# Three unread TensorE products after each of picks 54 to 60 of an eight-core encoder layer

## Chip, cores and metric

The kernel runs on the 8 NeuronCores of one Trainium2 chip, one launch, the same program on every core. No core talks to another: each holds 64 of the 512 tokens. The metric is the device time in microseconds of the slowest of the 8 cores.

## The reference, cut to what matters

One layer of an encoder with float32 data: three branches (neighbourhood attention, pooling, attention over a memory) are gated and summed into `h`, then comes a feed-forward part that picks experts. The change lies in this last part:

```python
def chunk(hb):                                   # 64 tokens of the normed h
    q = (hb @ w_q).reshape(B, T, PEER_HEADS, 2, PEER_QDIM // 2)
    s = jnp.einsum('bthpd,hpnd->bthpn', q, sub_keys).astype(jnp.float32)
    s1, i1 = lax.top_k(s[..., 0, :], PEER_TOPK)
    s2, i2 = lax.top_k(s[..., 1, :], PEER_TOPK)
    ...
    top_s, pos = lax.top_k(cand, PEER_TOPK)
    eidx = jnp.take_along_axis(cidx, pos, axis=-1)
    g = jax.nn.softmax(top_s, axis=-1)
    u_sel = u[eidx]
    v_sel = v[eidx]
    a = jax.nn.gelu(jnp.einsum('btd,bthkd->bthk', hb, u_sel).astype(jnp.float32), approximate=False)
    return jnp.einsum('bthk,bthkd->btd', (g * a).astype(hb.dtype), v_sel)
```

There are 8 heads with 16 experts each for every token, out of 16384 experts. `u` and `v` have rows of 1024 numbers.

## The kernel before, in words

A core holds its 64 tokens twice over the 128 partitions: one copy for heads 0 to 3, one for heads 4 to 7. So a *pick* is one expert for each of 128 (token, head group) pairs, and there are `PICKS` = 64 of them, 16 for each of four `SLOTS`. The program is written engine by engine by hand, with semaphores between the engines.

The first part (the branches, `h`, the expert queries and scores) streams 23 weight blocks through a ring of six buffers. Then come the picks. Each goes through five engines in order:

- GpSimd (`run_gpsimd`, L670 to L683) issues an indirect DMA at L681 that gathers 128 rows of `uv` into a gather buffer; a row holds the expert's row of `u` and its row of `v`, 8 KB together. There are `NUV` = 12 gather buffers, so the gather of pick j waits until pick j - 12 has been summed (`rows_used`, L677).
- VectorE (`dot`, L929) waits for the gather and forms the dot product of the `u` half with the normed token.
- ScalarE (L603) takes the gelu of it.
- VectorE (`row_weights`, L937) writes the selection matrix, 128 x 64 numbers in one of `NSEL` = 4 buffers `select`; it holds gelu times softmax share. It first waits until pick j - 4 has been summed (L936).
- TensorE (L431 to L440) waits for `row_weights` and adds select.T @ v-half to bank 7, with one product for each 512 columns, L438. The two products write partitions 0 to 63 and 64 to 127 of the bank, each with 64 columns of the array, and run side by side. The last of the two counts up `rows_used`.

VectorE works in program order: the weights of pick j - 1 come behind the dot product of pick j, but at the end (L954 to L963) it runs dot 62, weights 61, weights 62, dot 63, weights 63. When all 64 picks are summed, L967 adds bank 7 to `h`, and SyncE stores the result (L130).

A float32 product appears in the trace as two MATMUL records. So a pick is 4 records, and a product of full width, 128 rows by 128 columns by 512, is 2 records. Bank 6 is read last by VectorE at L948, before the picks begin. TensorE elsewhere runs unread products too: `warm` (L206) at the start of the program and ahead of the expert part.

Of the kernel before, what the change touches and what calls it, by code (L numbers as in the profile page):

```python
# [20 lines left out]
P = 128  # L21
D = 1024
# [20 lines left out]
PICKS = SLOTS * TOPK  # L43
HALF = 512
# [20 lines left out]
EARLY = 2  # L65
NEXT = 2
NSEL = 4

CONSTS = [("ident", P), ("iota", TOPK), ("mask", HALO),
          ("inv_count", 4 * T), ("mix_g", KD), ("mem_g", KD), ("ffn_g", KD),  # L70
# [20 lines left out]
def gather_buffer(mem, j):  # L91

    return mem["ring"][:, last_weights(j) % RING, (j % 2) * 2 * D:(j % 2 + 1) * 2 * D]
# [41 lines left out]
def run_tensor(pe, sem, mem):  # L135
    bank, ident = mem["bank"], mem["ident"]
# [178 lines left out]
    for m in range(4):  # L315
        e, j = divmod(m, 2)
        rows = slice(e * T, (e + 1) * T)
# [3 lines left out]
                         start=False, stop=True)  # L321
# [39 lines left out]
    for e in range(2):  # L361
# [3 lines left out]
        for j in range(KW):  # L365
            if e == 0 and j % 2 == 0:
                pe.wait_ge(sem["mT_ready"], j // 2 + 1)
            for c in range(2):
                last = pe.matmul(bank[3][c * T:(c + 1) * T, :], mem["mT"][:, 2 * j + e, :], w[:, j, c * HALF:(c + 1) * HALF],  # L369
                                 start=False, stop=(e == 1 and j == KW - 1))  # L370
# [60 lines left out]
    for j in range(PICKS):  # L431
        pe.wait_ge(sem["row_weights"], j + 1)
        if j == 0:

            pe.wait_ge(sem["h_roots"], 1)
        rows = gather_buffer(mem, j)
        for half in range(2):
            last = pe.matmul(bank[7][half * T:(half + 1) * T, :], mem["select"][:, j % NSEL, :],  # L438
                             rows[:, D + half * HALF:D + (half + 1) * HALF], start=(j == 0), stop=(j == PICKS - 1))
        last.then_inc(sem["rows_used"], 1)  # L440

# [243 lines left out]
def run_vector(dve, sem, mem):  # L687
# [244 lines left out]
    def row_weights(j):  # L932

        dve.wait_ge(sem["gelus"], j + 1)
        if j >= NSEL:
            dve.wait_ge(sem["rows_used"], j - NSEL + 1)  # L936
        dve.tensor_scalar(mem["select"][:, j % NSEL, :], mem["both_halves"][:, 0:T], mem["gelu"][:, j:j + 1],  # L937
                          mem["share"][:, j:j + 1], ALU.mult, ALU.mult).then_inc(sem["row_weights"], 1)
# [31 lines left out]
def build(nc, io):  # L970
# [78 lines left out]
    def tiny(name, shape, dtype=F32):  # L1049
        at(small[0], name, shape, dtype)  # L1050
        small[0] += 32 * -(-int(np.prod(shape[1:])) // 8) / KB
# [24 lines left out]
    tiny("expert", [P, PICKS], U32)  # L1076
    tiny("select", [P, NSEL, T])
    assert small[0] <= 207.5, small[0]

    with nc.Block() as block:  # L1080
        @block.sync
        def _(sp):
            run_sync(sp, sem, mem, io)

        @block.tensor
        def _(pe):
            run_tensor(pe, sem, mem)

        @block.scalar
        def _(act):  # L1090
            run_scalar(act, sem, mem)

        @block.gpsimd
        def _(pool):
            run_gpsimd(pool, sem, mem, io)

        @block.vector
        def _(dve):
            run_vector(dve, sem, mem)
# [95 lines left out]
```

## Time and profile before

| | us |
|---|---|
| median of 3 runs (366.21 to 367.16) | 366.4 |
| the profiled execution | 367.18 |
| its span, first to last instruction, core 3 (slowest) | 365.4 |
| spans of the other cores | 362.2 to 365.0 |
| TensorE busy, core 3 | 265.4 (73%) |
| VectorE busy, core 3 | 166.7 (46%) |
| indirect gathers: bytes, share of the 16 DMA engines' span | 67.11 MB, 54.2% |
| weight loads and the rest: bytes, share | 50.28 MB, 41.5% |

How to read it: the span is what the trace covers, and the profiled execution's own time is 1.8 us longer. The profile page cuts the span of the slowest core into 40 slices of 9.1 us. The granted clock of TensorE is a share of 2.4 GHz: 1.0 is 2.4 GHz and 0.5 is 1.2 GHz, and a number between them means that it changed within the stretch. Times in rows are microseconds from the span's start. A group of MATMUL rows ends when its last result is out, so it reaches a little past the start of the next group.

### The profile page before, as it was taken

What the parts mean: (1) busy time and instruction counts of PE and PEld (TensorE: products, weight loads), DVE (VectorE), ACT (ScalarE), POOL (GpSimd) and SP (SyncE); (2) the same over time, 40 slices, a digit from 0 to 9 for tenths busy, and PEclk for the clock granted to TensorE, in tenths of its full rate; (3) what the DMA queues carried; (4) which work ended last, traced back from release to release, by engine and by line L of the source; (5) the groups of instructions that cost most, each with busy time, mean ns of one, the idle gap of its engine ahead of it and who ended that gap; (6) DMA issues with size and microseconds to landing.
All of it is one profiled execution on the core that took longest, in us unless ns stands there. A gap on an engine that the chain in (4) does not pass through costs nothing.

```text
span 365.4 us, 3057 instructions; the slowest of 8 cores (362.2 to 365.4 us)
## 1 busy us (share of the span) xinstructions
PE 265.4 (73%) x1080; PEld 96.6 (26%) x1080; DVE 166.7 (46%) x452; ACT 56.7 (16%) x147; POOL 102.3 (28%) x124
## 2 busy tenths in 40 slices
PE   5899889999999998647666662756633665666565
PEld 2445444465434336424110010200100100100001
DVE  1322133332000311997744459845579645544443
ACT  3124101151032001112100030100300001300000
POOL 1699100000000000653734331264420643340000
PEclk9899999999999999967955555585565855555556
DMA  7999999999999999999999999999999999999970
GB/s 184 312 321 334 323 325 348 341 335 337 340 330 344 339 343 335 332 330 331 340 325 346 337 345 338 320 344 334 340 338 335 325 327 343 339 340 337 336 267 31
DMA packets 13530, 117.57 MB, mean 322 GB/s; under 512 B 1510, under 2 KB 1510, under 8 KB 2028
## 3 DMA queue, kind: packets, MB, share of 16 engines
q0 software_dynamic: 9216, 67.11, 54.2%
q1 hardware_dynamic: 4300, 50.28, 41.5%
q8 instruction: 8, 0.13, 0.2%
q14 instruction: 6, 0.05, 0.1%
HBM read 117.13 MB, written 0.26 MB: 321 GB/s over the span
## 4 chain that ended last, share of the span: by engine, by line
DMA 49%; PE 33%; DVE 7%; issue 4%; POOL 4%; SPq 1%; ACT 0%; POOLq 0%; DVEq 0%
DMA ring<-in_uv,expert 39%; DMA ring<-in_w 10%; PE bank L203 8%; PE bank L187 6%; PE bank L438 6%; PE bank L154 4%; POOL ring L681 3%; PE bank L369 2%; PE bank L144 1%; PE bank L390 1%; PE bank L277 1%; PE bank L193 1%; DVE memnT L702 1%; DVE eq L865 1%; DVE eq L869 1%
## 5 line engine op out<-in xcount | busy, mean ns | idle before, releaser
L438 PE MATMUL bank<-ring,select 128*64 128x512 f32 x256 | 111.2, 984 | 78.5 <-DVE select L937 78.5
L929 DVE CUSTOM_DVE_ANT_0 ring<-ring,hn 128x1024 f32<-128x1024 f32 x64 | 78.3, 1224 | 69.5 <-DMA ring<-in_uv,expert 69.4
L681 POOL DMA_INDIRECT ring<-in_uv,expert x64 | 74.3, 1161 | 104.8 <-PE bank L438 90.5
L438 PEld LDWEIGHTS bank<-ring,select 128*64 128x64 f32 x256 | 19.3, 193 | 168.9 <-DVE select L937 163.3
L603 ACT ACTIVATE gelu<-dot 128x1 f32<-128x1 f32 x64 | 12.9, 203 | 164.5 <-DVE dot L929 164.5
L655 POOL CAST early_number<-where 128x4 f32<-128x4 uint32 x1 | 0.2, 189 | 109.5 <-DVE early_first L894 109.5
L203 PE MATMUL bank<-ring,memnT 128*128 128x512 f32 x64 | 28.4, 597 | 1.0 <-DVE memnT L702 1.0
L187 PE MATMUL bank<-ring,xs 128*64 128x512 f32 x96 | 21.9, 599 | 1.4 <-DMA ring<-in_w 1.3
L937 DVE TENSOR_SCALAR select<-both_halves,gelu,share 128x64 f32<-128x64 f32 x64 | 20.5, 321 | 2.2 <-ACT gelu L603 2.1
L390 PE MATMUL bank<-ring,hgT 128*64 128x256 f32 x128 | 17.8, 439 | 2.8 <-DMA ring<-in_w 2.2
L203 PEld LDWEIGHTS bank<-ring,memnT 128*128 128x128 f32 x64 | 11.9, 190 | 15.2 <-issue 13.8
L172 PE MATMUL bank<-ring,xnT 128*128 128x512 f32 x32 | 14.4, 602 | 0.0
L390 PEld LDWEIGHTS bank<-ring,hgT 128*64 128x64 f32 x128 | 11.1, 160 | 8.4 <-issue 3.8
L644 POOL TENSOR_TENSOR pooled<-wsum,consts 128x64 f32<-128x64 f32 x32 | 10.2, 356 | 0.3
L187 PEld LDWEIGHTS bank<-ring,xs 128*64 128x64 f32 x96 | 6.4, 136 | 13.9 <-issue 12.0
L451 ACT ACTIVATE sq<-bank 128x512 f32<-128x512 f32 (+1 forms) x6 | 2.9, 491 | 41.0 <-PE bank L203 20.8
L172 PEld LDWEIGHTS bank<-ring,xnT 128*128 128x128 f32 x32 | 6.3, 199 | 8.2 <-issue 7.7
L209 PE MATMUL bank<-qz 128*128 128x512 f32 x10 | 7.2, 872 | 1.3 <-POOL qz L608 1.3
L824 DVE COPY xprobT<-bank 128x512 f32<-128x512 f32 x1 | 0.7, 692 | 15.1 <-PE bank L144 15.1
L369 PE MATMUL bank<-ring,mT 128*64 128x512 f32 x32 | 7.2, 598 | 0.3 <-ACT mT L454 0.3
L176 PE MATMUL bank<-ring,xnT 128*64 128x256 f32 x64 | 7.3, 382 | 0.0
L154 PE MATMUL bank<-ring,xs 128*64 128x256 f32 x64 | 7.3, 381 | 0.0
(199 smaller groups left out, 232.9 us busy)
## 6 DMA issues: line engine op xcount, KB each, us to landing
ring<-in_w SPq DMA_DIRECT2D x21, 2048.0 KB, 27.0
ring<-in_w SPq DMA_DIRECT2D x2, 1024.0 KB, 12.8
mem<-in_mem SPq DMA_DIRECT2D x1, 1024.0 KB, 22.6
keysT<-in_keysT SPq DMA_DIRECT2D x1, 1024.0 KB, 32.5
ring<-in_uv,expert POOLq DMA_INDIRECT x64, 29.9
xh<-in_xh SPq DMA_DIRECT2D x1, 768.0 KB, 6.8
bias<-in_bias SPq DMA_DIRECT2D x1, 384.0 KB, 29.4
consts<-in_consts SPq DMA_DIRECT2D x1, 312.0 KB, 7.8
```

The costliest lines, as they stand in the source:

```text
L154: last = pe.matmul(out[e * T:(e + 1) * T], tokens(k), w[:, k, cols], start=(k == 0), stop=(k == rows - 1))
L172: last = pe.matmul(whole[:], xnT[:, k, 0:P], w[:, k, :], start=(k == 0), stop=(k == KD - 1))
L187: last = pe.matmul(bank[7][e * T:(e + 1) * T, :], mem["xs"][:, KW * part + kk, :], w[:, kk, e * HALF:(e + 1) * HALF], start=(part == 0 and ...
L203: last = pe.matmul(out[:], memnT[:, k, c * P:(c + 1) * P], w[:, k, :], start=(k == 0), stop=(k == KD - 1))
L369: last = pe.matmul(bank[3][c * T:(c + 1) * T, :], mem["mT"][:, 2 * j + e, :], w[:, j, c * HALF:(c + 1) * HALF], start=False, stop=(e == 1 ...
L390: last = pe.matmul(bank[s % 2][e * T:(e + 1) * T, 0:QUART], mem["hgT"][:, 2 * j + half, :], w[:, half * KW + j, e * QUART:(e + 1) * QUART] ...
L438: last = pe.matmul(bank[7][half * T:(half + 1) * T, :], mem["select"][:, j % NSEL, :], rows[:, D + half * HALF:D + (half + 1) * HALF], sta ...
L603: act.activation(mem["gelu"][:, j:j + 1], mem["dot"][:, j:j + 1], ACT.Gelu).then_inc(sem["gelus"], 1)
L644: ins = pool.tensor_tensor(out[:, k, :].rearrange("p (r c) -> p r c", c=OWN), src[:, rows, own], mem["inv_count"][:, g, :].rearrange("p (r ...
L681: pool.indirect_dma_start(out=gather_buffer(mem, j), out_offset=None, in_=io["uv"], in_offset=bass.IndirectOffsetOnAxis(ap=mem["expert"][: ...
L929: dve.tensor_tensor_reduce(out=u, in0=u, in1=mem["hn"], scale=1.0, scalar=0.0, op0=ALU.mult, op1=ALU.add, accum_out=mem["dot"][:, j:j + 1] ...
L937: dve.tensor_scalar(mem["select"][:, j % NSEL, :], mem["both_halves"][:, 0:T], mem["gelu"][:, j:j + 1], mem["share"][:, j:j + 1], ALU.mult ...
```

## The change

After the sums of pick j, for j from 54 to 60, TensorE runs three products of full width (128 rows, 128 columns, 512 columns moving). Both operands are the `v` half of the gather buffer that pick j has just used. The result goes to bank 6, with `start` and `stop` set, and nothing reads it. No semaphore is waited for or counted up by them. No instruction of another engine changes, and no instruction changes its place.

```diff
+FILLED = 10
+FILLS = 3
...
             last = pe.matmul(bank[7][half * T:(half + 1) * T, :], mem["select"][:, j % NSEL, :],
                              rows[:, D + half * HALF:D + (half + 1) * HALF], start=(j == 0), stop=(j == PICKS - 1))
         last.then_inc(sem["rows_used"], 1)
+        if PICKS - FILLED <= j < PICKS - 3:
+
+            for n in range(FILLS):
+                pe.matmul(bank[6][:], rows[:, D:D + P], rows[:, D:D + HALF], start=True, stop=True)
```

## Rows read from the trace of the kernel before

**Rows 1.** The chain that ended last, core 3: start us, us, what.
```profile
324.49 30.78 DMA ring<-in_uv,expert
...
356.81 5.41 PE bank L438 x12
...
362.24 0.69 DVE out L967
```
**Rows 2.** Timeline of TensorE, picks 54 and 60: start us, us, line, op, xcount, idle before.
```profile
334.77 1.97 PE L438 MATMUL bank<-ring,select 128*64 128x512 f32 x4 [1.44 <-DVE select L937]
...
353.79 1.97 PE L438 MATMUL bank<-ring,select 128*64 128x512 f32 x4 [1.15 <-DVE select L937]
```
**Rows 3.** Two stretches: us, TensorE busy (records), granted clock, DMA share, GB/s.
```profile
334.70:356.80 22.10, 13.82 (x28) 0.50 0.87 301
356.80:362.20 5.40, 5.39 (x12) 0.50 0.00 2
```
**Rows 4.** Timeline of GpSimd and of VectorE: the last gather, the last weights.
```profile
327.34 1.71 POOL L681 DMA_INDIRECT ring<-in_uv,expert  x1 [1.74 <-PE bank L438]
...
359.25 0.31 DVE L937 TENSOR_SCALAR select<-both_halves,gelu,share 128x64 f32<-128x64 f32 x1 [0.27 <-ACT gelu L603]
```
**Rows 5.** Timeline of TensorE in the first part: unbroken runs of both widths.
```profile
25.08 7.13 PE L172 MATMUL bank<-ring,xnT 128*128 128x512 f32 x16
32.14 3.67 PE L176 MATMUL bank<-ring,xnT 128*64 128x256 f32 x32
...
49.62 5.74 PE L203 MATMUL bank<-ring,memnT 128*128 128x512 f32 x13
55.20 1.46 PE L257 MATMUL bank<-kT,qz 128*128 128x192 f32 x8
...
76.32 0.44 PE L144 MATMUL bank<-consts,qn 128*128 128x128 f32 x2
76.69 3.65 PE L187 MATMUL bank<-ring,xs 128*64 128x512 f32 x16
80.27 0.87 PE L144 MATMUL bank<-consts,na_shares 128*128 128x128 f32 x6
```
**Rows 6.** Timeline of TensorE around two unbroken runs of picks.
```profile
230.57 7.49 PE L438 MATMUL bank<-ring,select 128*64 128x512 f32 x20 [9.44 <-DVE select L937]
...
280.41 6.59 PE L438 MATMUL bank<-ring,select 128*64 128x512 f32 x20 [9.44 <-DVE select L937]
287.69 1.08 PE L438 MATMUL bank<-ring,select 128*64 128x512 f32 x4 [0.68 <-DVE select L937]
```
**Rows 7.** Single microseconds: us, TensorE busy (records), granted clock, DMA share, GB/s.
```profile
236.00:237.00 1.00, 1.00 (x4) 0.70 0.88 303
...
284.00:285.00 1.00, 1.00 (x8) 0.81 0.90 311
290.00:291.00 1.00, 0.00 (x0) 1.00 0.93 295
291.00:292.00 1.00, 0.97 (x4) 0.60 1.15 336
...
362.00:363.00 1.00, 0.20 (x2) 0.56 0.00 0
```
**Rows 8.** Spans and mean granted clock of two cores.
```profile
core 3: 365.4 us, clock 0.757
...
core 5: 365.0 us, clock 0.756
```
**Rows 9.** Timeline of TensorE on core 5: pick 54 and the last three.
```profile
335.09 1.97 PE L438 MATMUL bank<-ring,select 128*64 128x512 f32 x4 [1.05 <-DVE select L937]
...
356.95 4.83 PE L438 MATMUL bank<-ring,select 128*64 128x512 f32 x12 [0.89 <-DVE select L937]
```
**Rows 10.** Groups by line: busy us, mean ns of one, idle before.
```profile
L203 PE MATMUL bank<-ring,memnT 128*128 128x512 f32 x64 | 28.4, 597 | 1.0 <-DVE memnT L702 1.0
L209 PE MATMUL bank<-qz 128*128 128x512 f32 x10 | 7.2, 872 | 1.3 <-POOL qz L608 1.3
```

## The prediction, made before the changed kernel ran

> **What bounds the kernel now.** I read the chain that ended last first, then the timeline of TensorE over the last picks, then the clock. The chain shows that up to 355 us the kernel waits for gathers. After that comes one stretch of TensorE: the sums of picks 61, 62 and 63, 12 records, from 356.81 to 362.22; VectorE's last add and the store follow. So whatever moves the end of these 12 records moves the kernel by the same amount, and nothing else behind 356.81 does [rows 1].
>
> The timeline [rows 2] shows how TensorE gets there. Pick 54 starts at 334.77, pick 60 at 353.79, so a pick comes every (353.79 - 334.77) / 6 = 3.17 us. Each takes 1.97 us, and TensorE then idles for about a microsecond until VectorE's next `select`. In that stretch and in the last one the granted clock is 0.50, that is 1.2 GHz, with TensorE busy 13.82 of 22.10 us [rows 3]. The last three picks take 5.41 us at this clock. An earlier pick, at 287.69 with the clock at 2.4 GHz, took 1.08 us instead of 1.97 [rows 6]. That difference is all that extra work on TensorE could win; whether it fits into the idle time is the question.
>
> **What is added, step by step.** Only TensorE gets instructions: 7 times 3 products, 42 records. Four prices decide.
>
> (1) A product of full width at 2.4 GHz. In the run of L203 13 records fill the time from 49.62 until the next line takes over at 55.20 [rows 5]: 5.58 / 13 = 0.429 us a record, 0.86 us a product. All the weight loads of such a run are inside this price.
>
> (2) The change of width. A pick uses 64 columns of the array for each half, an added product 128. The second run of L172 (the value product) lies between the two runs of L176, which use 64 columns: from 25.08 to 32.14 it takes 7.06 us for 16 records [rows 5], where 16 x 0.429 is 6.86. So going in and out costs 0.20 us. The run of L187, 64 columns, ends with such a change and also began with one: 3.58 us for 16 records that run in pairs, where 8 x 0.429 is 3.43, so 0.15 us. I take both in full, because each of the seven picks is followed by such a change and each group of three by the change back.
>
> (3) A pick and its three products, at 2.4 GHz, is then 2 x 0.429 + 0.15 = 1.01 us for the pick and 6 x 0.429 + 0.20 = 2.77 us for the three, together 3.78 us. That is more than the 3.17 us between picks. From pick 54 on TensorE has no idle time left: it falls behind by 0.6 us with each pick, and so it stays at work until all seven are done.
>
> (4) The rise of the clock. Three unbroken runs in this trace show it. The run that began at 230.57 got 2.4 GHz at 236.60 (granted 0.70 in that microsecond, so 0.4 of it at the high level), the one of 280.41 at 284.38 (0.81), the one of 356.81 at 362.88 (0.56) [rows 1, 6, 7]. That is 6.0, 4.0 and 6.1 us after the start. I take 5.0, between these ends, because TensorE was already busy two thirds of the time before pick 54, where two of the three runs followed a long idle. In these 5 us the work goes at half speed, so 2.5 us are lost; by the ends it is 2.0 to 3.05. After that the clock should hold: TensorE never idles, and where rows show a fall, at 291, an empty stretch lies ahead of it [rows 7].
>
> The sum, on core 3: pick 54 starts at 334.77 as before. Seven picks with their products take 7 x 3.78 = 26.46, the clock costs 2.5: 363.73. Only then come picks 61 to 63, whose weights have been ready since 359.56 at the latest [rows 4], at 0.86 + 0.86 + 1.08 = 2.80: TensorE is done at **366.5** where it was done at 362.2. The last three picks gain 2.6 us and start 6.9 us later. That is **4.3 us slower**, on the profiled execution 367.18 + 4.3 = 371.5. The profiled execution is 0.8 us above the median of the runs, so against that I say 366.4 + 4.3 = **370.7 us**, 1.2% slower.
>
> **What costs nothing, and what covers it.** Gathers: the last one is issued at 327.34 [rows 4], before pick 54. No later gather waits for a `rows_used`, so the lag cannot hold up a DMA. VectorE: the weights of pick 63 wait until pick 59 is summed. In my sum that is at 334.77 + 2.5 + 5 x 3.78 + 1.0 = 357.2, and these weights start at 359.25 [rows 4], so 2 us of cover remain; with a clock that rises a microsecond later half of a microsecond of it goes. Were the cover gone, VectorE would wait, but TensorE would still have work queued. Bank 6 has no reader any more, and the gather buffers of picks 54 to 60 are not filled again, so nothing waits for the products.
>
> **The slowest core.** The time is that of the slowest of eight. Core 5 starts pick 54 at 335.09 and ends its sums at 356.95 + 4.83 = 361.78, because its clock rose inside the last run [rows 9]. By the same sum it ends at 366.85, so it loses 5.1 us on a span of 365.0 [rows 8]: 370.1, against core 3's 365.4 + 4.3 = 369.7. The cores come together, and where the clock rises on each adds up to half a microsecond to the worst. I leave the median forecast where it is and put this into the upper end.
>
> **Rivals.**
> *A, no price for the change of width (chance 0.14).* If weights for the next width are loaded while the pick's products still run, the pair costs 8 x 0.429 = 3.43 us, 7 x 0.35 = 2.4 us less in all. That gives +1.9 us: 368.3. Rows 5 speak against it, but they were taken on other lines.
>
> *B, TensorE keeps pace, so the kernel gets faster (0.05).* This needs cheaper products. The place is the idle time between picks 54 and 61. If the seven groups are done in time, picks 61 to 63 run at 2.4 GHz and the end is set by the weights of pick 63, at 359.56 + 1.08 = 360.6: 1.6 us faster, 364.8. It breaks even at a group of (362.2 - 2.8 - 2.5 - 334.77) / 7 = 3.16 us, that is a product of (3.16 - 1.21) / 3 = 0.65 us instead of 0.86. For it: operands and target of the three are the same, so something might be saved. Against it: L203 spends 28.4 us on 32 products [rows 10], and `warm`, which repeats one product with the same operands, is not cheaper either [rows 10].
> The Trainium skill has a rule that would give B. "TensorE: Matmul & The Clock Gate", section "Back-to-back issue gap", says that in a real stream of weight loads and matmuls a matmul of 512 columns comes every 131 ns, against 216 ns for one by itself. By that ratio a product would cost 0.86 x 0.61 = 0.52 us (an estimate from that page), a group 2.77 us, and the change would win the 1.6 us. The trace disagrees: the 0.86 us is itself the price in such a stream.
>
> *C, the clock stays at 1.2 GHz (0.02).* Then a group takes about 7 us and the end lies near 334.77 + 49 + 5.4 = 389: 27 us slower, 393. Against it: every unbroken run of this trace got 2.4 GHz within 6.1 us.
>
> *D, no difference (0.04).* The products are dropped, or lag and gain cancel: 366.4. Unread products of `warm` do appear as records [rows 10], and cancelling needs the 3.16 us of B.
>
> **How the numbers follow.** The forecast has 0.75. Its own range goes from 4.0 us to 6.1 us of low clock (-0.5, +0.55), with half a microsecond more for the worst core and 0.4 for the scatter of runs: 369.8 to 372.2. With rival A at its lower end 368.3 - 0.3 the range is **368.0 to 372.2**, which leaves out about 1 in 10. A difference of 0.3%, 1.1 us, is what a measurement of this kernel can tell from none. Slower than that are the forecast, A and C: 0.91. Same is D: 0.04. Faster is B: 0.05.
>
> **What would show it.** The profile after should have 42 new records (less a few that a trace may miss). Right: TensorE without idle from pick 54 to the last add, the granted clock at 1.0 from about 340 on, groups 3.8 us apart, pick 60 near 360, picks 61 to 63 as 12 records in 2.8 us that begin near 363.7. The distance between groups tells the forecast from A (3.4) and B (TensorE idles again before `select`). I am wrong in the main step if TensorE waits for `select` between picks 57 and 61, or if the gathers, the weights of pick 63 or the picks before 54 move by more than the scatter between executions.

## The result, and the profile after

The changed kernel takes 371.2 us (median of 10 runs, 370.54 to 375.47), the kernel before 366.6 (10 runs beside it): ratio 1.0141, 95% interval 1.0109 to 1.0172, which is 4.0 to 6.3 us slower. The forecast was 370.7 us with a range of 368.0 to 372.2. In some of the runs below a part of the cores gets a granted clock of 0.81 in the first part and reaches the picks some 20 us later, with either kernel, so each is read by its ratio to the kernel before, taken over runs in the same state, or by the distances between picks, and not by the two medians.

The chain that ended last, in the profile of the changed kernel (core 0 is its slowest, 370.6 us), answers to [rows 1]:

```profile
302.95 31.00 DMA ring<-in_uv,expert
...
335.49 1.98 PE bank L440 x4
337.47 4.46 PE bank L446 x6
341.93 1.01 PE bank L440 x4
342.94 2.77 PE bank L446 x6
...
361.85 2.77 PE bank L446 x6
364.62 2.75 PE bank L440 x12
```

Before, the chain ran through a gather until 355. Now the last gather on it ends at 333.95, and from pick 54 to the end only TensorE stands in it, picks (L440) and added products (L446) in turn. All 42 new records are there, seven groups of six. TensorE's timeline, which answers to [rows 2], shows the distances:

```profile
335.49 1.98 PE L440 MATMUL bank<-ring,select 128*64 128x512 f32 x4 [1.60 <-DVE select L943]
337.40 4.53 PE L446 MATMUL bank<-ring 128*128 128x512 f32 x6
341.86 1.08 PE L440 MATMUL bank<-ring,select 128*64 128x512 f32 x4
342.87 2.84 PE L446 MATMUL bank<-ring 128*128 128x512 f32 x6
345.64 1.08 PE L440 MATMUL bank<-ring,select 128*64 128x512 f32 x4
...
356.99 1.08 PE L440 MATMUL bank<-ring,select 128*64 128x512 f32 x4
...
364.55 2.80 PE L440 MATMUL bank<-ring,select 128*64 128x512 f32 x12
```

No row behind pick 54 has an idle time in brackets. From pick 55, at 341.86, to pick 61, at 364.55, there are six groups in 22.69 us: 3.78 each. The granted clock, which answers to [rows 3, 7] (us; busy time of PE, PEld, DVE, ACT, POOL with records; clock; DMA share; GB/s):

```profile
340.00:341.00 1.00, 1.00 (x3) 0.43 (x2) 0.99 (x1) 0.00 (x0) 0.00 (x0) 0.58 0.79 262
341.00:367.40 26.40, 26.35 (x75) 8.40 (x73) 9.65 (x23) 1.42 (x7) 0.00 (x0) 1.00 0.50 175
```

The clock rose at 340.84 (0.58, so 0.16 of that microsecond at 2.4 GHz), 5.35 us after pick 54 began, and stayed there. VectorE's last weights, which answer to [rows 4]:

```profile
359.44 0.31 DVE L943 TENSOR_SCALAR select<-both_halves,gelu,share 128x64 f32<-128x64 f32 x1 [0.27 <-ACT gelu L609]
```

They come at 359.44 and wait only for the gelu, as before. They lie ready for almost five microseconds before TensorE starts pick 61. Nor did anything ahead of pick 54 move: over the eight cores pick 54 starts at 333.6 us on average in the profile before (332.0 to 335.1) and at 333.5 in the one after (332.1 to 335.5).

### The profile page after: what moved, and what is told of

It is laid out like the page before. It is cut to its first block, busy times and chain, and to the rows that moved or that the text cites. A ratio compares the mean times of both kernels' runs of the same rounds, so it can differ in the third digit from the quotient of the medians.

```text
span 370.6 us, 3141 instructions; the slowest of 8 cores (366.8 to 370.6 us)
## 1 busy us (share of the span) xinstructions
PE 277.0 (75%) x1122; PEld 104.0 (28%) x1122; DVE 166.7 (45%) x452; ACT 56.6 (15%) x147; POOL 99.8 (27%) x124
## 4 chain that ended last, share of the span: by engine, by line
DMA 46%; PE 41%; DVE 5%; issue 4%; POOL 2%; ACT 1%; POOLq 0%
DMA ring<-in_uv,expert 38%; PE bank L205 8%; DMA ring<-in_w 6%; PE bank L440 6%; PE bank L189 6%; PE bank L446 6%; PE bank L174 4%; PE bank L178 2%; PE bank L156 2%; PE bank L146 2%; POOL ring L687 2%; DMA xh<-in_xh 2%; PE bank L392 1%; PE bank L279 1%; DVE memnT L708 1%
## 5 line engine op out<-in xcount | busy, mean ns | idle before, releaser
L440 PE MATMUL bank<-ring,select 128*64 128x512 f32 x256 | 103.3, 927 | 75.4 <-DVE select L943 75.4
L687 POOL DMA_INDIRECT ring<-in_uv,expert x64 | 71.7, 1120 | 107.4 <-PE bank L440 99.3
L440 PEld LDWEIGHTS bank<-ring,select 128*64 128x64 f32 x256 | 19.2, 186 | 157.3 <-DVE select L943 145.6
L446 PE MATMUL bank<-ring 128*128 128x512 f32 x42 | 21.6, 653 | 0.0
L392 PE MATMUL bank<-ring,hgT 128*64 128x256 f32 x128 | 14.6, 380 | 1.4 <-DMA ring<-in_w 1.4
L174 PE MATMUL bank<-ring,xnT 128*128 128x512 f32 x32 | 15.3, 635 | 0.0
L446 PEld LDWEIGHTS bank<-ring 128*128 128x128 f32 x42 | 8.1, 206 | 14.2 <-issue 14.2
L392 PEld LDWEIGHTS bank<-ring,hgT 128*64 128x64 f32 x128 | 9.4, 137 | 5.3 <-DMA ring<-in_w 1.6
L211 PE MATMUL bank<-qz 128*128 128x512 f32 x10 | 8.2, 972 | 1.3 <-POOL qz L614 1.3
```

Of the source, the lines that this page charges most:

```text
L174: last = pe.matmul(whole[:], xnT[:, k, 0:P], w[:, k, :], start=(k == 0), stop=(k == KD - 1))
L392: last = pe.matmul(bank[s % 2][e * T:(e + 1) * T, 0:QUART], mem["hgT"][:, 2 * j + half, :], w[:, half * KW + j, e * QUART:(e + 1) * QUART] ...
L446: pe.matmul(bank[6][:], rows[:, D:D + P], rows[:, D:D + HALF], start=True, stop=True)
L687: pool.indirect_dma_start(out=gather_buffer(mem, j), out_offset=None, in_=io["uv"], in_offset=bass.IndirectOffsetOnAxis(ap=mem["expert"][: ...
```

## The experiments

Theory 1 is that of the prediction: what counts is whether a pick and its products take longer than the time between picks, plus what is lost before the clock rises. Theory 2 is that every added product costs something elsewhere, through its reads of the gather buffers or by its number. Theory 3 is that the loss is the work done at 1.2 GHz. All kernels compute the whole reference; the diffs are against the changed kernel.

**Two products instead of three (e1_two).**

```diff
-FILLS = 3
+FILLS = 2
```

> Two products instead of three after each of picks 54 to 60, 14 in all. Theory 1 (backlog: what counts is whether a pick with its products takes longer than the 3.17 us between picks): a group takes 1.01 + 4 x 0.429 + 0.20 = 2.92 us, less than 3.17, so TensorE works off what it lost at the low clock, picks 61 to 63 run at 2.4 GHz, and the end is set by the weights of pick 63: 0.7 to 1.6 us faster than before by core, about 365.0 (ratio 0.996). Theory 2 (each added product costs time elsewhere, by its reads of the gather buffers or its writes): two thirds of the loss of 4.6 us stay, about 369.6 (1.008). Theory 3 (the loss is the work done at 1.2 GHz before the clock rises, and little else): about the same loss as with three, 369 to 371.

Measured: 385.8 against 386.4 us, ratio 0.9983 (0.9937 to 1.0028). The loss is gone, which is against theories 2 and 3, by which the ratio would be 1.007 or more; the gain of 0.7 to 1.6 us is neither shown nor excluded by the interval. TensorE's timeline of this run:

```profile
354.19 1.97 PE L440 MATMUL bank<-ring,select 128*64 128x512 f32 x4 [1.41 <-DVE select L943]
...
359.32 1.08 PE L440 MATMUL bank<-ring,select 128*64 128x512 f32 x4
...
362.24 1.08 PE L440 MATMUL bank<-ring,select 128*64 128x512 f32 x4
...
376.86 1.94 PE L440 MATMUL bank<-ring,select 128*64 128x512 f32 x8
379.02 1.08 PE L440 MATMUL bank<-ring,select 128*64 128x512 f32 x4 [0.23 <-DVE select L943]
```

A group is 2.92 us, as worked out, and the backlog from the low clock is only just gone at the end: TensorE waits for `select` again, for the first time, 0.23 us before pick 63.

**One product (e2_one).**

```diff
-FILLS = 3
+FILLS = 1
```

> One product after each of picks 54 to 60. Theory 1: a group takes 1.01 + 0.86 + 0.20 = 2.07 us at 2.4 GHz and about 3.6 at 1.2 GHz; at the low clock that is over the 3.17 us between picks, so TensorE is busy without a break and the clock rises; then it idles a third of the time, and rows of before show no fall at such a share. Picks 61 to 63 at 2.4 GHz: as with two products, about 365.0 (0.996). Rival: a third of idle time lets the clock fall again, picks 61 to 63 run at 1.2 GHz on some cores or all: 366.5 (1.000).

Measured: 385.2 against 386.3 us, ratio 0.9956 (0.9937 to 0.9976), which is 1.7 us faster (0.9 to 2.4). This version beats both kernels. Its clock and its last picks:

```profile
353.00:360.00 7.00, 6.67 (x12) 0.55 1.00 331
362.00:379.80 17.80, 11.93 (x37) 1.00 0.72 240
```

```profile
375.64 1.94 PE L440 MATMUL bank<-ring,select 128*64 128x512 f32 x8 [1.23 <-DVE select L943]
378.76 1.08 PE L440 MATMUL bank<-ring,select 128*64 128x512 f32 x4 [1.19 <-DVE select L943]
```

TensorE is busy 11.93 of 17.80 us behind the rise, waits for `select` again before picks 58 to 61 and pick 63, and still has 2.4 GHz. Picks 61 to 63 are done at 379.84; at 1.2 GHz 12 records from 375.64 on would take 5.41 us [rows 1], until 381.05. By this estimate the clock brings 1.2 us, inside the interval of the measured gain. The chain that ended last in this profile goes through a gather until 376.87, then VectorE and ScalarE, and then only pick 63 (378.76, 1.10 us). So one pick of TensorE, already at 2.4 GHz, is all that is left behind the last gather.

**About as many products, spread over more picks (e5_spread).** 22 products instead of 21, two each:

```diff
-FILLED = 10
-FILLS = 3
+FILLED = 14
+FILLS = 2
...
+            other = mem["prob"].rearrange("p m t -> p (m t)")
             for n in range(FILLS):
-                pe.matmul(bank[6][:], rows[:, D:D + P], rows[:, D:D + HALF], start=True, stop=True)
+                pe.matmul(bank[6][:], other[:, 0:P], other[:, 0:HALF], start=True, stop=True)
```

> 22 products, one more than in the change, but two after each of picks 50 to 60 instead of three after each of 54 to 60 (operands from the old probabilities, since earlier gather buffers are filled again). Theory 1: a group of 2.92 us fits between picks, the backlog of the low clock is gone well before pick 61, so 0.7 to 1.6 us faster than before, about 365.0 (0.996). Theory 2 (the number of products counts): 371.4 (1.013). Theory 3 (work at the low clock): a loss of 2.5 us or more, 369.

Measured: 385.5 against 386.4 us, ratio 0.9978 (0.9951 to 1.0004). One product more than in the change, and no loss. So the number of products is not what costs; the gain is again too small for its interval.

**Other operands (e4_prob).** The edit of `e5_spread` without its two constants.

> The three products take their operands from the old buffer of attention probabilities instead of from the gather buffer that the pick has just used; all else as in the change. Theory 1: no difference to the change, 371.2 (1.013), groups 3.78 us apart. Theory 2 in its form that the products' reads hold up gathers or VectorE in the gather ring: most of the loss goes, 366.5 to 368.

Measured: 390.9 against 386.4 us, ratio 1.0111 (1.0045 to 1.0177), which agrees with the loss of the change. Its timeline has the same distances, 3.78 us from 358.22 to 362.00:

```profile
352.00 1.97 PE L440 MATMUL bank<-ring,select 128*64 128x512 f32 x4 [1.13 <-DVE select L943]
...
358.22 1.08 PE L440 MATMUL bank<-ring,select 128*64 128x512 f32 x4
...
362.00 1.08 PE L440 MATMUL bank<-ring,select 128*64 128x512 f32 x4
...
380.91 2.80 PE L440 MATMUL bank<-ring,select 128*64 128x512 f32 x12
```

So reading the gather buffers is not the cause.

**No change of width (e3_narrow).**

```diff
             for n in range(FILLS):
-                pe.matmul(bank[6][:], rows[:, D:D + P], rows[:, D:D + HALF], start=True, stop=True)
+                for half in range(2):
+                    pe.matmul(bank[6][half * T:(half + 1) * T, :], rows[:, D:D + T], rows[:, D:D + HALF], start=True, stop=True)
```

> Each of the three products is split into two of 64 columns on the two halves of bank 6, side by side as in a pick, so the array's width never changes; the columns streamed take the same time. Theory 1 with a price for the change of width (0.35 us a group): a group takes 8 x 0.429 = 3.43 instead of 3.78 us, 7 x 0.35 = 2.4 us less backlog, so 371.2 - 2.4 = 368.8, 2.0 to 2.2 us slower than before (1.006). Rival A of the prediction (no such price): as the change, 371.2. Theory 2: as the change or worse, as there are twice as many instructions.

Measured: 388.2 against 386.4 us, ratio 1.0034 (1.0016 to 1.0052). The rows, with picks 55 and 56 and the last three:

```profile
360.13 1.02 PE L440 MATMUL bank<-ring,select 128*64 128x512 f32 x4
...
363.56 1.02 PE L440 MATMUL bank<-ring,select 128*64 128x512 f32 x4
...
380.73 2.74 PE L440 MATMUL bank<-ring,select 128*64 128x512 f32 x12
```

A group is 3.43 us, to the hundredth what eight records at 0.429 make. As many columns pass through the array, in twice as many instructions, so theory 2 would have the loss of the change or more. It is 1.3 us by the ratio (0.6 to 2.0), a little under the 2.0 to 2.2 expected, instead of 4.3 (1.7 to 6.8) in `e4_prob`. The change of width was worked out at 2.4 us. It is the rows that show this number, 7 x (3.78 - 3.43); the interval of `e4_prob` is too wide to confirm it.

**A clock that is high already (e7_prewarm).** On top of `e4_prob`, ten products more:

```diff
+        if 44 <= j < PICKS - FILLED:
+            pe.matmul(bank[6][:], other[:, 0:P], other[:, 0:HALF], start=True, stop=True)
```

> The change with operands from the old probabilities, and one more product after each of picks 44 to 53, so that the clock should be at 2.4 GHz, and TensorE without backlog, when pick 54 comes: 31 products. Theory 1: the 2.5 us of the low clock go, 7 x 3.78 = 26.5 from 334.8 on, then 2.8 us: 364.0 on core 3 instead of 362.2, so about 2.1 us slower than before, 368.6 (1.006), although there are more products than in the change. Theory 2: 31/21 of the loss, 6.8 us, 373.4. Theory 3 (only the low clock costs): no loss, 366 or less.

Measured: 388.7 against 386.3 us, ratio 1.0036 (1.0009 to 1.0063). The clock before and after pick 54:

```profile
344.00:354.00 10.00, 6.40 (x18) 1.00 0.98 339
354.00:380.00 26.00, 25.99 (x70) 1.00 0.82 278
```

```profile
354.01 1.08 PE L440 MATMUL bank<-ring,select 128*64 128x512 f32 x4 [1.15 <-DVE select L945]
...
380.48 2.79 PE L440 MATMUL bank<-ring,select 128*64 128x512 f32 x12
```

From pick 54 to pick 61 it takes 26.47 us, which is 7 x 3.78. The loss is 1.4 us by the ratio (0.3 to 2.4); theory 1 had 2.1, theory 2 6.8. More products, less loss: theory 2 falls. There is no work at the low clock in this stretch and a loss all the same: theory 3 falls too, and what remains is the backlog. The term of the clock would be the difference to `e4_prob`, 2.9 us by the ratios, but the interval of `e4_prob` alone is 2.5 us to either side; this agrees with the 2.5 worked out, but does not measure it. The rows of the changed kernel do: its first group took 2.59 us more than 3.78.

**Three products, but late (e6_late).**

```diff
-FILLED = 10
+FILLED = 6
```

> Three products, but only after picks 58 to 60, 9 in all. Theory 1: core 3 would start pick 58 at 347.3; 3 x 3.78 = 11.3 us, 2.5 lost at the low clock, then 2.8 us for picks 61 to 63: 363.9 instead of 362.2, so 1.4 to 2.0 us slower than before, about 368.4 (1.005). That is three groups' lag of 0.6 us each plus the low clock, less the 2.6 us won on the last picks. Theory 2: 9/21 of the products, 9/21 of the loss, 2.0 us too; the two differ in the rows only: by theory 1 groups are 3.78 us apart and pick 61 starts without a wait.

Measured: 388.6 against 386.3 us (medians of 6 and 15 runs, no interval). The six runs spread from 386.5 to 389.8, so that the difference of 2.3 us is neither for nor against the 1.4 to 2.0 expected. Pick 59 begins at 371.23 and pick 60 at 375.01, again 3.78 apart, and pick 61 follows at 378.79 without a wait. As was said ahead of it, the time alone does not tell theories 1 and 2 apart.

**One product after every pick (e8_one_all).** The operands of `e4_prob`, one product, for all j below 61.

> One product after each of picks 0 to 60 (operands from the old probabilities). Theory 1: the gathers keep the DMA engines busy up to 355 us whatever TensorE does, so only the end gains: about 365.0 (0.996), as with one product after the last seven. Rival: the bursts of picks behind VectorE's selections get longer by the added products, buffers come free later, gathers start later: slower than before by a microsecond or more. Or the bursts get shorter at 2.4 GHz and gathers start sooner: faster than 365.

Measured: 385.3 against 386.3 us, ratio 0.9953 (0.9930 to 0.9975), the gain of `e2_one` and no more. On core 5, the slowest of this profile, the granted clock is 0.98 from 190 to 240 us, 0.87 from 240 to 300 and 0.97 from 300 to 376; before, on core 3, it was 0.50 from 291 to 334.7. The chain that ended last still goes through gathers, the last from 346.38 to 377.42, and then through pick 63 alone. So a higher clock through the picks brings nothing beyond the last three: gathers set the pace ahead of them.

**The change once more (e9_change_again).** No edit.

> The change itself once more, as the anchor for the other runs, some of which ran on chips whose kernel before takes 386 us instead of 366. Theory 1: what happens ahead of pick 54 does not matter, so the loss is the same 4 to 5 us (ratio 1.011 to 1.014), groups 3.78 us apart. A rival by which the loss comes from the state of one chip: any other difference.

Measured: ratio 1.0180 (1.0115 to 1.0245). It lies above the 1.011 to 1.014 expected, but its interval holds the 1.0141 of the first measurement. Groups are 3.78 us apart (picks at 341.87 and 345.65), and pick 61 begins at 364.56, within 0.01 us of its time in the first profile.

**One narrow product (e10_one_narrow).** `e3_narrow` with:

```diff
-FILLED = 10
-FILLS = 3
+FILLED = 12
+FILLS = 1
```

> One product, split into two of 64 columns side by side, after each of picks 52 to 60, so there is no change of width. Theory 1: a group takes 4 x 0.429 = 1.72 us at 2.4 GHz and 3.4 us at 1.2 GHz, so the clock rises as with one product of full width, and picks 61 to 63 run at 2.4 GHz: 0.7 to 1.6 us faster than before (ratio 0.996). Rival: without the price of the width TensorE is busy too small a part of the time and the clock falls back: no difference to before.

Measured: ratio 1.0006 (0.9961 to 1.0051), which decides nothing. The rival is not borne out by the rows of cores 0, 2 and 6, where every pick from 54 to 60 takes 1.08 us, as at 2.4 GHz. But the profile says why this version may win less than `e2_one`. The last picks on core 7 and their clock, and the last pick on core 6:

```profile
356.08 1.94 PE L440 MATMUL bank<-ring,select 128*64 128x512 f32 x8 [1.38 <-DVE select L944]
360.60 1.98 PE L440 MATMUL bank<-ring,select 128*64 128x512 f32 x4 [2.58 <-DVE select L944]
```

```profile
359.00:360.00 1.00, 0.00 (x0) 1.00 0.00 0
360.00:361.00 1.00, 0.40 (x2) 0.64 0.00 0
361.00:362.00 1.00, 1.00 (x4) 0.50 0.00 0
```

```profile
360.27 1.09 PE L440 MATMUL bank<-ring,select 128*64 128x512 f32 x4 [2.43 <-DVE select L944]
```

On core 7 TensorE waited 2.58 us for the weights of pick 63, the clock fell, and that pick ran at 1.2 GHz. On core 6 it waited 2.43 us, and the pick still ran at 2.4 GHz. Whether this is why the whole shows no gain was not tried apart.

## Why the prediction was right, step by step

- *Price of a product and of the change of width.* Right. A group was forecast at 3.78 us, 1.01 for the pick and 2.77 for the products; the rows after show 341.86, 342.87, 345.64. Rival A, groups of 3.43, is out for the change; `e3_narrow` has exactly them once the width stays the same.
- *Backlog.* Right. TensorE never waits behind pick 54, and about the same number of products costs nothing where a group is shorter than the 3.17 us between picks (`e5_spread`). Rival B does not hold: a product stayed at 0.86 us, the difference between a group with three of them (3.78) and one with two (2.92, `e1_two`). Nor does the ratio of 131 to 216 ns in the Trainium skill ("TensorE: Matmul & The Clock Gate", section "Back-to-back issue gap") hold for this stream.
- *The clock.* Right within its bounds: 5.35 us against the 5.0 taken and 4.0 to 6.1 allowed. The first group took 335.49 to 341.86, 6.37 us, so 2.59 us more than 3.78; forecast 2.5. That the 5.0 came so close is in part luck. Over the eight cores of this profile the rise came 4.6 to 6.1 us after the start of pick 54, and the first group cost 2.2 to 3.0 us more than 3.78. The bounds came from three runs of core 3 in the trace before, and one of these was misread: its records ended at 362.22, so the clock rose at 362.88 with TensorE already idle, and it does not belong to the unbroken runs that got 2.4 GHz. On core 7 of that trace the clock rose 3.3 us after the start of the last run, sooner than the bounds allow. The reason given for 5.0, that TensorE had already been busy, was not tested.
- *The last three picks.* Right: 2.80 us forecast, 2.80 in the row.
- *VectorE's cover.* Right that nothing waits: pick 59 is summed at about 358.0, the weights of pick 63 start at 359.44. The cover was 1.4 us, not 2.
- *The whole.* With the measured term of the clock the sum closes on core 0: 335.49 + 26.46 + 2.59 + 2.80 = 367.34, and the rows end at 364.55 + 2.80 = 367.35. The measured loss is 4.6 us by the medians, 5.2 by the ratio, against 4.3, which the interval of 4.0 to 6.3 holds; so no step is shown to be too small. If one was, the rows point at the gain on the last three picks. It was taken from core 3, where they took 5.41 us before; on the other cores they took 4.4 to 5.4, as on some the clock rose within them, so there is less to win. Between the two profiles the mean span of the eight cores grew by 4.8 us, from 363.8 to 368.6. Core 0, the slowest now, also starts pick 54 0.7 us later than core 3 did, but such starts spread over 3 us in either profile.

## What to carry to other kernels

Filler that keeps TensorE's clock up has to fit, at the high clock, into the time between the real pieces of work, with all that it costs there: its own duration, the change of width in and out, and a margin with which the backlog from before the rise is worked off. Here three products of 0.86 us made a group of 3.78 us for a gap of 3.17, and cost 4.0 to 6.3 us; one product won 0.9 to 2.4 us, and more filler ahead of it (`e8_one_all`) won no more. Add up the group first, from runs of the same shape in the trace, and look at whether TensorE still waits for someone after it.

## What the runs showed of the hardware that was not expected

The price of the change of width was forecast from other lines; the runs show it beside its opposite. Three products of 128 columns between two pairs of 64 make a group of 3.78 us, about 0.35 us more than their columns, and the same columns in pairs of 64 make one of 3.43 us, with nothing on top. What was open before the runs is how the clock fares with idle time. In `e2_one` it stayed at 2.4 GHz from 362.00 to 379.80 with TensorE busy 11.93 of 17.80 us; before, it stayed at 1.2 GHz from 334.70 to 356.80 with TensorE busy 13.82 of 22.10 us [rows 3]. In neither stretch did it change; the stretches differ in the level at which they began.
